# Head norms during the input panels, and gate panels cut by token tile with the head turns between the halves

**Profile.** How to read it: one execution, slowest core, us unless ns; L and a number is a source line. 1 busy time by engine, 2 the same in 40 slices (tenths; PEclk the granted TensorE clock), 3 DMA queues, 4 the chain that set the end, 5 groups by cost and what they waited for, 6 DMA issues and landing times.

```text
span 1849.0 us, 22062 instructions
## 1 busy us (share of the span) xinstructions
PE 1768.0 (96%) x8510; PEld 1303.6 (71%) x8510; DVE 1052.9 (57%) x2078; ACT 361.3 (20%) x885; POOL 190.8 (10%) x126
## 2 busy tenths in 40 slices
PE   7999999989899999999999999999999999999997
PEld 6886488644746886476785759994668776689953
DVE  6776565343654777561163048996812451369985
ACT  1111000140511111102261112220012340222210
POOL 1212111000020222111000100002110000000010
PEclk9999999989999999999989999999999899999999
DMA  9644364521164545346412525543455205164440
GB/s 327 198 147 172 115 223 137 203 69 68 47 200 149 178 166 182 114 136 177 168 47 83 178 71 180 183 160 136 156 140 187 89 1 188 63 200 154 171 159 23
DMA packets 162502, 265.59 MB, mean 144 GB/s; under 512 B 4008, under 2 KB 105684, under 8 KB 162270
## 3 DMA queue, kind: packets, MB, share of 16 engines
q1 hardware_dynamic: 157470, 248.18, 39.9%
q0 software_dynamic: 4768, 15.48, 2.5%
q10 hardware_dynamic: 160, 0.52, 0.1%
HBM read 262.56 MB, written 1.08 MB: 143 GB/s over the span
## 4 chain that ended last, share of the span: by engine, by line
PE 75%; DVE 15%; DVEq 4%; ACT 3%; issue 2%; DMA 1%; SPq 0%; ACTq 0%
PE psum L764 14%; PE psum L924 11%; PE psum L820 9%; PE psum L737 8%; PE psum L727 6%; PE psum L1042 4%; PE psum L1077 3%; PE psum L1303 3%; PE psum L1260 3%; PE psum L714 3%; DVE work L2296 3%; PE psum L975 2%; PE psum L876 2%; DVE ring L1813 2%; PE psum L862 2%
## 5 line engine op out<-in xcount | busy, mean ns | idle before, releaser
L608 POOL TENSOR_TENSOR work<-ring,work 128x1024 f32<-128x1024 f32 (+1 forms) x57 | 141.4, 2481 | 803.9 <-DVE work L1815 803.9
L924 PE MATMUL psum<-ring,work 128*128 128x512 f32 x352 | 161.1, 593 | 2.7 <-DVE work L2329 2.7
L1811 DVE TENSOR_TENSOR work<-ring 128x1024 f32<-128x1024 f32 (+1 forms) x83 | 102.2, 1232 | 80.1 <-PE psum L924 77.7
L737 PE MATMUL psum<-ring,x_t 128*128 128x512 f32 x320 | 140.0, 595 | 7.4 <-ACT x_t L1361 7.4
L924 PEld LDWEIGHTS psum<-ring,work 128*128 128x128 f32 x352 | 66.3, 190 | 84.3 <-issue 79.9
L924 PE MATMUL psum<-work 128*128 128x512 f32 x264 | 122.6, 593 | 0.1
L737 PEld LDWEIGHTS psum<-ring,x_t 128*128 128x128 f32 x320 | 60.0, 190 | 81.5 <-issue 71.8
L1955 DVE CUSTOM_DVE_ANT_0 work<-psum,work 128x256 f32<-128x256 f32 (+1 forms) x96 | 31.4, 364 | 140.6 <-PE psum L1042 140.5
L1813 DVE TENSOR_TENSOR ring<-ring 128x1024 f32<-128x1024 f32 (+1 forms) x83 | 102.3, 1232 | 6.2
L1815 DVE TENSOR_TENSOR work<-ring 128x1024 f32<-128x1024 f32 (+1 forms) x83 | 99.6, 1200 | 6.5 <-issue 0.4
L1042 PE MATMUL psum<-work 128*128 128x256 f32 (+2 forms) x416 | 90.0, 351 | 3.9 <-ACT work L1596 2.2
(11 more groups left out here) (253 smaller groups left out, 2933.5 us busy)
## 6 DMA issues: line engine op xcount, KB each, us to landing
ring<-in_ffn_w_up_dram SPq DMA_DIRECT2D x66, 1024.0 KB, 8.0
ring<-in_w_in_dram SPq DMA_DIRECT2D x21, 2048.0 KB, 7.9
ring<-in_ffn_w_down_dram SPq DMA_DIRECT2D x20, 2048.0 KB, 7.8
ring<-in_ffn_w_gate_dram SPq DMA_DIRECT2D x22, 1024.0 KB, 5.5
ring<-in_xa_wkv_dram SPq DMA_DIRECT2D x8, 2048.0 KB, 8.0
ring<-in_w_out_dram SPq DMA_DIRECT2D x6, 2048.0 KB, 8.7
ring<-in_xa_wq_dram SPq DMA_DIRECT2D x4, 2048.0 KB, 7.8
ring<-in_xa_wo_dram SPq DMA_DIRECT2D x4, 2048.0 KB, 9.5
```

The source lines that it names most:

```text
L608: nc.gpsimd.tensor_tensor(t4, quarters(n, chunks, pitch)[2], t2, ALU.subtract).then_inc(fourth_ready, 1)
L737: return mm(bank(banks[2 * i + h]), acts[:, c, i * P:(i + 1) * P], ring[:, (n0 + c // 4) % RING, o:o + 512], start=(c == 0), stop=(c == KD ...
L924: last = mm(sums[p], acts[p][:, q, :], rhs[:, i, :], start=(q == 0), stop=(q == KF // 2 - 1))
L1811: v.tensor_tensor(t3, b22, b12, ALU.subtract)
```

**Timings so far.**

| | us |
|---|---|
| median of three runs | 1854.23 |
| the three runs | 1853.72, 1854.23, 1860.33 |
| the profiled execution's own time | 1850.81 |
| its span, first to last instruction | 1849.0 |

**Reference program.**

```python
proj = h @ w_in                                   # 1024 -> 7880 columns
a_qkv, b_qk, b_v, c_qkv, ix, gates = jnp.split(proj, SPLIT_POINTS, axis=-1)
qa = rms_norm(a_qkv[:, :, 0], qk_gain[0, 0]);  ka = rms_norm(a_qkv[:, :, 1], qk_gain[0, 1])   # 12 + 12 heads of 64
qb = rms_norm(b_qk[:, :, 0:2], qk_gain[1, 0]); kb = rms_norm(b_qk[:, :, 2:4], qk_gain[1, 1])  # 8 + 8 heads
qc = rms_norm(c_qkv[..., :256], qk_gain[2, 0]); kc = rms_norm(c_qkv[..., 256:320], qk_gain[2, 1])  # 4 + 1 heads
raw = einsum('bqhe,bke->bqhk', q_idx, k_idx) * 64 ** -0.5         # 8 index heads, one index key
score = einsum('bqh,bqhk->bqk', w_idx * 8 ** -0.5, relu(raw))     # then the top 64 keys of each query
...                                                               # attentions A, B and C on these heads
g = sigmoid(gates)                                # 3072 columns, used after the attentions
```

**Patch.**

`head_norm` is split in two. `head_sums` squares and adds per token tile; `head_gains` waits for the reciprocal roots and does the multiplications. For A they run inside DVE's `project` behind panels 3 and 4, for B behind panels 6 and 7; C's sums follow the last panel. ACT's `rstd(4)` and `rstd(5)` go behind its corner copies of panels 4 and 7, `rstd(6)` and the exponential for lambda ahead of the gates. `heads_ready` now counts A, B, index key, C. `gate(j)` becomes `gate(j, i)`, one token tile at a time, and the turns and index scores go between the halves. The diff, cut to its core (ACT's list follows PE's order, with whole gates):

```diff
-            def gate(j):
-                rows_stationary(P_WIN + 10 + j, [G_WIN + 10 + j], XT, KD, 512, 512)
+            def gate(j, i):
+
+                n = P_WIN + 10 + j
+                arrived(n)
+                o = group(G_WIN + 10 + j)
+                for k in range(KD):
+                    last = mm(o[:, i * 512:i * 512 + 512], XT[:, k, i * P:(i + 1) * P],
+                              ring[:, n % RING, k * 512:k * 512 + 512], start=(k == 0), stop=(k == KD - 1))
+                if i == TT - 1:
+                    last.then_inc(panel_done, 1)
...
+            gate(0, 0)
+            pe.wait_ge(heads_ready, 3)
             turn_heads(B_IDX, [P1[:, :, C_IQ + j * P:C_IQ + (j + 1) * P] for j in range(4)] + [dup[:, :, 0, :]])
...
+            gate(0, 1)
+            turn_a(0)
+            turn_a(1)
+            index_scores(0)
+            gate(1, 0)
+            turn_a(2)
+            turn_a(3)
+            index_scores(1)
+            gate(1, 1)
...
+            gate(2, 1)
+            turn_b(2)
+            turn_b(3)
+            index_scores(4)
+            gate(3, 0)
             pe.wait_ge(heads_ready, 4)
             turn_heads(B_C, [P1[:, :, C_CQ + j * P:C_CQ + (j + 1) * P] for j in range(2)] + [dup[:, :, 1, :]])
...
+            index_scores(5)
+            gate(3, 1)
+            index_scores(6)
+            gate(4, 0)
+            index_scores(7)
+            gate(4, 1)
+            gate(5, 0)
+            gate(5, 1)
...
-            project_copies(2, B_N2, WINS, C_WIN)
+            project_copies(2, B_N2, WINS, C_WIN, None, None, {4: lambda: rstd(4, 48), 7: lambda: rstd(5, 32)})
...
+            def head_sums(c0, n, scratch):
+
+                for i in range(TT):
+                    x = P1[:, i, c0:c0 + n * HD]
+                    sq = W[:, scratch:scratch + n * HD]
+                    v.tensor_tensor(sq, x, x, ALU.mult)
+                    dr()
+                    v.tensor_reduce(VR[:, i * n:(i + 1) * n], sq.rearrange("p (a b) -> p a b", b=HD), AX.X, ALU.add)
+                    dr()
+                v.tensor_scalar(VR[:, 0:TT * n], VR[:, 0:TT * n], 1.0 / HD, RMS_EPS, ALU.mult, ALU.add).then_inc(var_ready, 1)
...
+            project(F_WIN, WINS, G_WIN, C_WIN, 0, N_ATT, B_N2 + 4, {
+                3: lambda: head_sums(C_AQ, 24, W_MEM),
+                4: lambda: head_gains(4, C_AQ, ((12, 0), (12, 1))).then_inc(heads_ready, 1),
+                6: lambda: head_sums(C_BQ, 16, W_MEM),
+                7: lambda: head_gains(5, C_BQ, ((8, 2), (8, 3))).then_inc(heads_ready, 1)})
+            dr()
+            head_sums(C_CQ, 5, W_L)
```

More of the change, by code:

```diff
@@ L1136, in index_scores, with turn_a, turn_b @@
                 last.then_inc(raw_ready, 1)
-            gate(0)
-            pe.wait_ge(heads_ready, 1)
-            turn_heads(B_IDX, [P1[:, :, C_IQ + j * P:C_IQ + (j + 1) * P] for j in range(4)] + [dup[:, :, 0, :]])
[L1141 to L1146, removed]
+            heads_a = [P1[:, :, j * P:(j + 1) * P] for j in range(12)]
+            heads_b = [P1[:, :, C_BQ + j * P:C_BQ + (j + 1) * P] for j in range(8)]
+            def turn_a(c):
+                turn_heads(B_A + c, heads_a[2 * c:2 * c + 2])
+            def turn_b(c):
+                turn_heads(B_B + c, heads_b[2 * c:2 * c + 2])
+            gate(0, 0)
+            pe.wait_ge(heads_ready, 3)
+            turn_heads(B_IDX, [P1[:, :, C_IQ + j * P:C_IQ + (j + 1) * P] for j in range(4)] + [dup[:, :, 0, :]])
+            gate(0, 1)
[7 more added lines that the diff above has]
+            gate(1, 1)
+            turn_a(4)
+            turn_a(5)
+            index_scores(2)
+            gate(2, 0)
+            turn_b(0)
+            turn_b(1)
+            index_scores(3)
+            gate(2, 1)
[3 more added lines that the diff above has]
+            gate(3, 0)
             pe.wait_ge(heads_ready, 4)
             turn_heads(B_C, [P1[:, :, C_CQ + j * P:C_CQ + (j + 1) * P] for j in range(2)] + [dup[:, :, 1, :]])
[L1149 to L1155, removed]
+            index_scores(5)
[6 more added lines that the diff above has]
+            gate(5, 1)
             pe.wait_ge(turned_out, B_C + 2)
@@ L1380, in rstd_and_turn, with project_copies @@
                     turned_rows(b0, XT, l, range(2 * i, 2 * i + 2))
-            def project_copies(k, b0, count, c0, l_norm=None, l=None):
+            def project_copies(k, b0, count, c0, l_norm=None, l=None, between={}):
                 def first(j):
@@ L1395, in project_copies @@
                     first(j)
+                    if j in between:
+                        between[j]()
             def first_copies(g0, c0, turn_second_tile, h_batch, flip):
@@ L1500, in index_relu @@
                            scale=HD ** -0.5).then_inc(relu_ready, 1)
[L1502 to L1508, removed]
             def batch_out_keys(b, pairs):
@@ L1526, in _, with heads_of_a, heads_of_b @@
             activation(lam[:, 2:4], lam[:, 0:2], ACT.Exp).then_inc(sig_exp, 1)
-            gate(2)
[L1528 to L1533, removed]
+            def heads_of_a(c):
+                if c < 3:
+                    batch_out(B_A + c, QTA[:, 2 * c:2 * c + 2, :])
+                else:
+                    batch_out_keys(B_A + c, [(ka(4 * (c - 3) + 2 * j), ka(4 * (c - 3) + 2 * j + 1)) for j in range(2)])
+            def heads_of_b(c):
+                if c == 0:
+                    batch_out(B_B, P1[:, 0, 768:1280])
+                elif c == 1:
+                    act.wait_ge(turned, B_B + 2)
+                    activation(qb(2), bank(turn_bank(B_B + 1))[:, 0:T], ACT.Copy)
+                    activation(qb(3), bank(turn_bank(B_B + 1))[:, T:512], ACT.Copy).then_inc(turned_out, 1)
+                else:
+                    batch_out_keys(B_B + c, [(kb(4 * (c - 2) + 2 * j), kb(4 * (c - 2) + 2 * j + 1)) for j in range(2)])
+            for c in range(3):
+                batch_out(B_IDX + c, QTI[:, 2 * c:min(2 * c + 2, 5), :])
+            heads_of_a(0)
+            heads_of_a(1)
+            gate(0)
+            index_relu(0)
+            heads_of_a(2)
+            heads_of_a(3)
+            index_relu(1)
+            gate(1)
+            heads_of_a(4)
+            heads_of_a(5)
+            index_relu(2)
+            heads_of_b(0)
+            heads_of_b(1)
+            index_relu(3)
+            gate(2)
+            heads_of_b(2)
+            heads_of_b(3)
+            index_relu(4)
             batch_out(B_C, P1[:, 0, C_IQ:C_IQ + 512])
             batch_out_keys(B_C + 1, [(kc(0), kc(1))])
-            for u in range(4):
-                index_relu(u)
+            index_relu(5)
             gate(3)
-            for u in range(4, 8):
-                index_relu(u)
+            index_relu(6)
+            index_relu(7)
             gate(4)
@@ L2039, in _, with head_gains @@
             rms_rows(2, 1, *gathered(0, 0.5, 1.0))
[L2040 to L2054, removed]
+            def head_sums(c0, n, scratch):
[7 more added lines that the diff above has]
+                v.tensor_scalar(VR[:, 0:TT * n], VR[:, 0:TT * n], 1.0 / HD, RMS_EPS, ALU.mult, ALU.add).then_inc(var_ready, 1)
+            def head_gains(k, c0, parts):
+                dve.wait_ge(rstd_ready, k + 1)
                 n = sum(h for h, _ in parts)
-                sq = SCR[:, 0:TT * n * HD].rearrange("p (i c) -> p i c", i=TT)
                 x = P1[:, :, c0:c0 + n * HD]
[L2059 to L2062, removed]
                 for i in range(TT):
@@ L2073, in head_norm @@
                 return last
-            head_norm(4, C_AQ, ((12, 0), (12, 1))).then_inc(heads_ready, 1)
+            dve.wait_ge(s_in, 48)
+            for j in range(3):
+                v.tensor_scalar(qk_gain[:, 2 * j, :], qk_gain[:, 2 * j, :], HD ** -0.5, None, ALU.mult)
+            project(F_WIN, WINS, G_WIN, C_WIN, 0, N_ATT, B_N2 + 4, {
[5 more added lines that the diff above has]
+            head_sums(C_CQ, 5, W_L)
+            for j in range(2):
+                v.tensor_tensor_reduce(out=SCR[:, 640 + 64 * j:704 + 64 * j], in0=lam_in[:, 2 * j, :], in1=lam_in[:, 2 * j + 1, :],
+                                       scale=1.0, scalar=0.0, op0=ALU.mult, op1=ALU.add, accum_out=lam[:, j:j + 1])
+            dr()
+            v.tensor_copy(lam[:, 6:8], lam[:, 0:2]).then_inc(sig_in, 1)
+            dve.wait_ge(group_free, G_WIN + 10)
+            for i in range(TT):
+                for s in range(2):
+                    last = v.tensor_copy(dup[:, i, 0, s * HD:(s + 1) * HD], P1[:, i, C_IK:C_IK + HD])
+            last.then_inc(heads_ready, 1)
             v.tensor_scalar(P1[:, :, C_IW:C_IW + 8], P1[:, :, C_IW:C_IW + 8], 8 ** -0.5, None, ALU.mult)
-            dr()
-            head_norm(5, C_BQ, ((8, 2), (8, 3))).then_inc(heads_ready, 1)
-            head_norm(6, C_CQ, ((4, 4), (1, 5)))
+            head_gains(6, C_CQ, ((4, 4), (1, 5)))
             dr()
@@ L2084, in _ @@
             last.then_inc(heads_ready, 1)
[L2086 to L2090, removed]
             dve.wait_ge(sig_exp, 1)
```

5 lines of the change are left out of this document (removed).

**Outcome.** The kernel now needs 0.8% less time.

Beside the kernel before, the changed kernel took 1842.2 us (median of four executions, 1841.5 to 1843.1), the kernel before 1856.6 (1853.7 to 1860.3): ratio 0.992, 95% interval 0.990 to 0.994. So it is faster, by 14.4 us where 21 were forecast: above the forecast's own 1827 to 1836 and near the upper end of the wider range. Over all executions whose clock is on record, 20 of the changed kernel and 39 of the kernel before, the means are 1838.4 and 1854.3: 15.9 us less.

What follows compares the result with a forecast made beforehand. PE, busy 96%, bounds the kernel through gaps and half clock; the gate stage falls from 117.8 to 97.3 or 96.2 us (gain 20.5 or 21.6, taken as 21), so 1854.2 - 21 = 1833, range 1827 to 1836, up to 1843 with rivals.

Steps and rivals of the forecast that it cites:

- the forecast's own 1827 to 1836: Whole kernel: median of after set at 1833, gain 18 to 24 us, chance 80%.
- the wider range: Whole kernel: the forecast's 1827 to 1836 extended up to 1843 for (b) and (c).
- The sum of the stage: First gate panel to first attention matmul: PE's list at full clock takes 97.3 (or 96.2) us against 117.8.
- The second way of adding it up: Same stage: 12.2 of idle goes, gates 3 and 4 give back 1.3 + 2.9, turns and scores some 4.5.
- ACT's cover: Gate stage: each slot has a 6.87 us half gate; heaviest ACT slot, gate 2, needs 4.8, slack some 3.
- DVE's cover: Input panels: added norm work costs PE nothing; worst backlog leaves 8.0 us, 3.7 after 4.3 of POOL contention.
- two bounds for POOL: Input panels, POOL's sum beside DVE: no loss, or 2.15 us in each of A's sums, A's gains, B's sums.
- the wait I set against it: Input panel 7: PE wants the weight sums at 322.30, DVE has them at 314.3.
- (a): Gate stage: clock falls at each of nine interruptions, 26 to 41 lost out of 21 gained, 1859 to 1874; chance 4%.
- (b): Input panels: DVE comes late, panels from 6 on lose 4 to 10 us in all, 1837 to 1843; chance 8%.
- (c): Gate stage: ACT's list becomes the bound, six slots each lose 1.2, 7 us, 1840; chance 8%.
- rival (d): Attention: gain given back through a different clock history, first units move by 3 either way, inside the range; no chance given.

Runs made afterwards that it cites:

- the first, second and third repeat: The changed kernel run again without edit, each time beside the kernel before: medians 1840.7, 1834.0 and 1839.2 us, each at ratio 0.991.
- The filled kernels: Changed kernel plus 21, or in a lighter version 14, matmuls nobody reads where PE waits in the first attention: medians 1833.8 and 1835.9 us, ratios 0.990 and 0.989.
- the split-only kernel: Changed kernel's half gates with turns and scores between them, but head norms behind the input panels as before: median 1835.3 us, ratio 0.990 against the kernel before.

**Why the prediction was right, and where it was off.**

**The sum of the stage** was right: 97.3 (96.2 to 97.3) forecast, 97.02 in the first profile and 97.01 in each of the other three. The second way of adding it up, idle and half clock apart, holds too: PE's idle time fell by 12.4 us (117.79 - 103.89 against 97.02 - 95.55) where 12.2 were forecast, and its busy time by 8.3 where 1.3 + 2.9 + 4.5 = 8.7 were. The half clock of before in this stage, 10.2 us in weight, is gone from every profile of the changed kernel; it lay in three stretches, of which the prediction names two and overlooks the one from 381 to 386 behind the 0.80 of the earlier trace rows. That the total agrees to 0.3 us owes something to luck: from start to start the half gates took 83.6 for 82.4, and the turns and scores 12.2 for 13.7.

**ACT's cover** was right: 4.7 measured for 4.8 in the heaviest slot, and no wait of PE on a key copy or a relu. The one wait on its copies is 0.25, in the index turns, where about half of the first 0.79 was to stay.

**DVE's cover** was right in size, 3.56 left where 3.7 were worked out with POOL's sum beside two of the new operations. Of the two bounds for POOL, nothing or 2.15 in each of three stretches, the upper one came true: 2.20 in A's squares, 2.18 in A's gains, and 2.19 in B's squares (3.41 for 1.22). PE paid nothing for it, as taken. The Trainium skill, SBUF — State Buffer, section "Who interferes with whom", has it as an exclusive lock on the shared ports, held for a whole instruction; here the squares that met POOL's 2.36 us took 2.20 longer, in agreement. What was incomplete is the wait I set against it: the emptying of the banks is as near as the weight sums.

**The rivals.** (a) fell: nine interruptions, not one half gate below full speed. By the Trainium skill, TensorE: Matmul & The Clock Gate, section "A second HAM failure mode: psum-queue depth-cycling", short idles between matmul groups that cycle PSUM buffers make the clock swing; the slots, with 0.25 us of idle in all, kept 1.00, and the changed kernel's attention, which has such idles, fell in four profiles of four, so these traces agree; the attention of the kernel with the early norms alone, with the same idles, kept 1.00 in its first 24 us. (b) and (c) fell: no wait of PE on DVE in the panels, none on ACT beyond the 0.25.

**The step that was off** is rival (d) and the way from the stage to the whole: "its first units are a similar ping-pong and could move by 3 either way; it is inside the range", and the median of after as that of before less 21. A different clock in the attention was named; its place and its size were wrong. The first units didn't move: up to the last turn the attention took 44.2 us before and 44.1 after. From that turn on and in the start of the network behind it, the first profile after lost 5.5 us (53.92 - 51.26 and 33.07 - 30.23), not 3 at most, and in later stages some 5 more. I treated the half clock outside the stage as a constant of the program, while the loss goes from 20 to 39 us among 20 executions of the changed kernel (30 to 45 among 39 of the kernel before).

Counted over all of them, the mean loss fell from 38.2 to 32.2, by 6.0 with an error of about 1.3, though 10.2 left the stage in the profiles; the rest fell by 9.9 (1816.1 to 1806.1). So the measured gain is 9.9 + 6.0 = 15.9 in place of 20.8, and by this count some 4.2 us were given back outside the stage. That the change gives them back isn't shown: the 10.2 rests on one profile of before, and between kernels run beside each other the loss fell by 7.0, 6.4 and 10.0 (the first, second and third repeat), which would leave 3.2, 3.8 and 0.2.

**Luck.** The first result, 1842.2, lies inside the stated range only because room up to 1843 had been added for rivals (b) and (c), neither of which came. Of the later medians of the same kernel, 1834.0 lies in the forecast's own 1827 to 1836, and 1840.7 and 1839.2 don't.

**What stays open** is what decides, in one execution or another, which of the stretches outside appear. That the split order makes them isn't shown, and one run speaks against it: with the gates whole again, the kernel with the early norms alone had the same fall behind its first attention, and two of the four profiles of the changed kernel lack it. That fall in the kernel with the early norms alone:

```profile
516.08:550.00 33.92, 33.18 (x82) 0.91 0.65 202
```

The later start by a half gate didn't decide it either. The filled kernels say only that the first fall of the attention went where its idle time was filled.

**What to carry to other kernels.**

Where small dependent steps alternate between engines next to large panels, cut the panels and lay the steps between the pieces: the wait is hidden, and the clock that falls during the ping-pong is saved with it, here 12.4 us of idle time and 8.3 of slower matmuls. Before work is put under a cover, list every wait of the covered engine on the one that gets the work, the release of its buffers too, and count each POOL operation beside a DVE operation with two inputs from the work memory as nearly its full length (2.2 of 2.36 us here). And forecast the whole from the stage only after asking how much of the time outside it varies from execution to execution; one profile doesn't tell.

**What the runs showed of the hardware that was not expected.**

- The granted clock is not a fixed pattern of a program: the same kernel lost 20.1 to 38.7 us to stretches at 0.50, and its time followed, 1827.9 to 1844.2 us. The stretches come at recurring places (around 890, 915, 1420 and 1445 us in all four profiles of the changed kernel; 492 to 507 in two of them).
- Behind a single wait of 2.95 us inside dense panels the clock fell, in the one execution that has it: the 16 matmuls after it took 5.38 us instead of 3.62. Behind the wait of 1.15 in the split-only kernel it did not: its stage stays at 1.00.
- Matmuls that nobody reads, 47.53 us of busy PE instead of 41.81 in the attention, made it 0.8 us shorter than the unfilled one beside it.
